# Down projections in seven-product units, with a third such step in some gate-up units, in a three-block fp32 network

**Profile.** The page is one execution under the profiler, slowest core; times in us unless marked ns, Lnnn a source line. Parts: engine busy times, 40 slices in busy tenths (PEclk is TensorE's granted clock), DMA queues, the critical chain, the costliest instruction groups (busy, mean ns, idle before and its releaser), DMA issues.

```text
span 2604.5 us, 30682 instructions
## 1 busy us (share of the span) xinstructions
PE 2571.7 (99%) x11993; PEld 2132.1 (82%) x11993; DVE 1782.9 (68%) x2043; ACT 1334.2 (51%) x1839; POOL 234.1 (9%) x290
## 2 busy tenths in 40 slices
PE   9999999999999999999999999999999999999998
PEld 7888877888888888887788888888888888888886
DVE  6876756785787478765556686787578765565656
ACT  6453355574475356644454564466447654434432
POOL 1000011200000000050033300000000033130000
PEclk9999999999999999999999999999999999999999
DMA  7552225655665566556555665665566555556664
GB/s 228 182 166 89 80 91 154 210 178 194 211 201 179 201 211 200 183 198 209 180 170 194 207 198 186 202 196 192 194 208 196 179 201 164 177 177 181 196 224 154
DMA packets 251441, 477.94 MB, mean 184 GB/s; under 512 B 19336, under 2 KB 23168, under 8 KB 250656
## 3 DMA queue, kind: packets, MB, share of 16 engines
q1 hardware_dynamic: 246064, 467.92, 55.6%
q10 hardware_dynamic: 4656, 7.15, 0.8%
q0 software_dynamic: 576, 0.90, 0.2%
HBM read 473.82 MB, written 2.10 MB: 183 GB/s over the span
## 4 chain that ended last, share of the span: by engine, by line
PE 93%; DVE 4%; ACT 1%; issue 1%; ACTq 0%; DMA 0%; SPq 0%; POOL 0%; DVEq 0%
PE ps L1283 18%; PE ps L1285 18%; PE ps L1284 18%; PE ps L1297 11%; PE ps L1296 11%; PE ps L1298 11%; DVE w_lo L1895 1%; PE ps L1041 1%; PE ps L1403 1%; DVE gs L1563 1%; PE ps L1389 1%; ACT e_s L1023 0%; PE ps L1393 0%; DVE w_lo L1891 0%; PE ps L1268 0%
## 5 line engine op out<-in xcount | busy, mean ns | idle before, releaser
L1895 DVE TENSOR_TENSOR w_lo<-raw,w_hi 128x1024 fp32r<-128x1024 f32 (+1 forms) x552 | 677.3, 1245 | 348.7 <-ACT w_hi L881 343.6
L881 ACT CAST w_hi<-raw 128x1024 fp32r<-128x1024 f32 (+1 forms) x552 | 564.5, 1045 | 454.5 <-PE ps L1285 393.1
L1283 PE MATMUL ps<-w_hi,xh 128*128 128x512 f32 (+1 forms) x1184 | 471.6, 398 | 6.2 <-DVE w_lo L1895 5.6
L907 ACT CAST w_hi<-raw 128x1024 fp32r<-128x1024 f32 x320 | 335.0, 1053 | 257.8 <-PE ps L1298 206.2
L1956 DVE TENSOR_TENSOR w_lo<-raw,w_hi 128x1024 fp32r<-128x1024 f32 x320 | 383.0, 1218 | 117.4 <-ACT w_hi L907 117.4
L1285 PE MATMUL ps<-w_hi,xl 128*128 128x512 f32 (+1 forms) x1184 | 459.8, 388 | 0.0
L1284 PE MATMUL ps<-w_lo,xh 128*128 128x512 f32 (+1 forms) x1184 | 459.3, 388 | 0.0
L1283 PE MATMUL ps<-w_hi,fh 128*128 128x512 f32 x1056 | 414.7, 393 | 1.9 <-DVE w_lo L1895 1.2
L1285 PE MATMUL ps<-w_hi,fl 128*128 128x512 f32 x1056 | 411.7, 390 | 0.0
L1284 PE MATMUL ps<-w_lo,fh 128*128 128x512 f32 x1056 | 411.5, 390 | 0.0
L1298 PE MATMUL ps<-w_hi,xl 128*128 128x512 f32 x1040 | 404.6, 389 | 0.0
(11 more groups left out here) (359 smaller groups left out, 2378.3 us busy)
## 6 DMA issues: line engine op xcount, KB each, us to landing
raw<-in_ffn_w_gate SPq DMA_DIRECT2D x176, 512.0 KB, 3.8
raw<-in_ffn_w_up SPq DMA_DIRECT2D x176, 512.0 KB, 4.7
raw<-in_ffn_w_down SPq DMA_DIRECT2D x176, 512.0 KB, 4.2
raw<-in_w_in SPq DMA_DIRECT2D x112, 512.0 KB, 3.8
raw<-in_even_w_in SPq DMA_DIRECT2D x80, 512.0 KB, 3.6
raw<-in_odd_w_in SPq DMA_DIRECT2D x64, 512.0 KB, 4.5
raw<-in_odd_w_out SPq DMA_DIRECT2D x32, 512.0 KB, 4.2
raw<-in_w_out SPq DMA_DIRECT2D x32, 512.0 KB, 4.7
```

Of the source, the lines that this page charges most:

```text
L881: act.copy(w_pair(w_hi, w2_hi, blk, k), raw[:, slot, 0:2, 0:blk.width]).then_inc(hi_ready, 1)
L907: act.copy(w_hi[:, step.at + 2 * c:step.at + 2 * c + 2, :], raw_pair(step, c)).then_inc(sw_hi, 1)
L1283: pe.matmul(acc(blk, t), hi_x[:, blk.lk0 + k, tok], hi_w, start=(k == 0), stop=False)
L1895: TT(w_pair(w_lo, w2_lo, blk, k), raw[:, slot, 0:2, 0:w], w_pair(w_hi, w2_hi, blk, k).bitcast(F32), ALU.subtract).then_inc(lo_ready, 1)
```

**Timings so far.**

- time before, median of 3: 2604.53 us (2603.8 to 2605.16)
- profiled execution: 2606.37 us, span 2604.5 us
- PE busy: 2571.7 us, 99%
- DVE busy: 1782.9 us, 68%
- ACT busy: 1334.2 us, 51%
- POOL busy: 234.1 us, 9%
- granted TensorE clock: 0.998
- chain that ended last: PE 93%, DVE 4%, ACT 1%

**Task.**

```python
def swiglu(hn, w_gate, w_up, w_down):
    return (jax.nn.silu(hn @ w_gate) * (hn @ w_up)) @ w_down

# first_block, for i in range(2):
    h = h + mixer_i(rms_norm(h, ...))
    h = h + swiglu(rms_norm(h, ffn_norm[i]), ffn_w_gate[i], ffn_w_up[i], ffn_w_down[i])
```

**Change tried.** The down projections of the first two thirds become units of the same kind as gate-up (`Down`): two per third, each 2 x 512 output columns, six steps (first third) or eight (second), with steps 0 and 4 as seven-product steps. Their activation sums are made by GpSimd from f (`sums_of_f`), split by ScalarE and VectorE; GpSimd adds the combined products to h (`merge`), VectorE the remaining banks (`c_out`). Unit 3's gate-up moves ahead of the first third's down units, so the last unit before a down third is turned in the way of the other units, without PE. Gate-up units 4, 7 and 10 have seven-product steps 0, 2 and 4 instead of 0 and 4. The last third stays as it was.

```diff
-PLACED = NPAIR - len(THIRDS)
+GATED = ((1, 4), (4, 7), (7, 11))
+PLACED = NPAIR - 1
...
-        self.sevens = (2, 4) if entry else (0, 4)
+        light = j in (GATED[1][0], GATED[2][0], NPAIR - 1)
+        self.sevens = (2, 4) if entry else (0, 2, 4) if light else (0, 4)
+        self.place_at, self.hi_at, self.lo_at = (3, 4), 6, 6
...
+class Down(Super):
...
+    def __init__(self, n, j, w, third):
+        lo, hi = THIRDS[third]
+        super().__init__(n, j, w, w, third)
+        self.down, self.lhs, self.sevens = True, "f", (0, 4)
+        self.left, self.right = [slice(BLK * (2 * j + c), BLK * (2 * j + c + 1)) for c in range(2)]
+        self.kt0 = 4 * lo
+        self.place_at, self.hi_at, self.lo_at = (3, 4), 5, 5
+        self.steps = [Step(i, i in self.sevens) for i in range(2 * (hi - lo))]
...
         for third, (lo, hi) in enumerate(THIRDS):
-            begin = max(lo, 1)
-            for i in range(begin, hi):
-                out.append(Super(n, i, gate, up, i == begin, i == hi - 1, third))
-            out.extend(Block("resid" if hi == NPAIR else "dh", j, [(down, BLK * j, BLK, 0)], BLK, nk=4 * (hi - lo),
-                             lhs="f", kt0=4 * lo, lk0=0, third=3 * n + third) for j in range(4))
+            for i in range(*GATED[third]):
+                out.append(Super(n, i, gate, up, third, i == 1, i == GATED[third][1] - 1))
+            if hi < NPAIR:
+                out.extend(Down(n, j, down, third) for j in range(2))
+                continue
+            out.extend(Block("resid", j, [(down, BLK * j, BLK, 0)], BLK, nk=4 * (hi - lo), lhs="f", kt0=4 * lo, lk0=0,
+                             third=3 * n + third) for j in range(4))
...
@@ ScalarE
+            def high_f(sb, c):
...
+                act.copy(sf_hi_of[:, c, :, :], sf_sum_of[:, c, :, :]).then_inc(sx_hi, 1)
...
+                    if sb.last and not sb.turned_by_pe and step.i == 4:
+                        high_f(sb, 0)
+                    if sb.down and sb.j == 0 and step.i == 0:
+                        high_f(sb, 1)
...
-                    if step.i == sb.sevens[1] + 1:
+                    if step.i == sb.sevens[-1] + 1:
                         act.wait_ge(m_ready, sb.at + 1)
                         act.wait_ge(f_turned, 2 * sb.n_placed)
+                        if sb.n_down:
+                            act.wait_ge(merged, 4 * sb.n_down)
                         act.copy(hb[:, 0, :], ps[:, M1, :]).then_inc(m1_copied, 1)
...
@@ TensorE
-                    k, at = 2 * step.i, step.at
+                    k, at = sb.slots[step.i] if sb.down else 2 * step.i, step.at
+                    if sb.down and sb.j == 0:
+                        pe.wait_ge(f_low, sb.placed(step.i))
...
@@ VectorE
+                if sb.down:
+                    if c == 0:
+                        dve.wait_ge(merged, 4 * sb.n_down + 4)
+                    t, bank, cut = ((0, C11, sb.left), (1, C21, sb.left), (0, C12, sb.right), (1, C22, sb.right))[c]
+                    TT(h[:, t, cut], ps[:, bank, :], h[:, t, cut], ALU.add).then_inc(c_free, 1)
+                    return
...
+            def low_f(sb, c):
...
+                TT(sf_lo_of[:, c, :, :], sf_sum_of[:, c, :, :], sf_hi_of[:, c, :, :].bitcast(F32),
+                   ALU.subtract).then_inc(sx_lo, 1)
...
@@ GpSimd
+            def sums_of_f(sb, c):
...
+                gp.wait_ge(f_low, sb.placed(sb.sevens[c]))
...
+                operand_sums(f_two, rows, f_four, lambda i: sf_sum_of[:, c, i, :], n)
...
+            def merge(sb):
...
+                gp.wait_ge(m_free, sb.at + 1)
+                for t, cut, part, op in ((0, sb.left, hb[:, 0, :], ALU.add), (1, sb.left, comb[:, 1, :], ALU.add),
+                                         (0, sb.right, comb[:, 0, :], ALU.subtract),
+                                         (1, sb.right, comb[:, 2, :], ALU.subtract)):
+                    gp.tensor_tensor(h[:, t, cut], h[:, t, cut], part, op).then_inc(merged, 1)
```

More of the change, by code:

```diff
@@ L115, with __init__, placed @@
     kind, width, lhs, by_act = "sb", BLK, "x", False
[L117 to L120, removed]
-        self.sevens = (2, 4) if entry else (0, 4)
-        self.steps = [Step(i, i in self.sevens) for i in range(KT // 2)]
+    def __init__(self, n, j, w_left, w_right, third, entry=False, last=False):
+        self.n, self.j, self.w_left, self.w_right, self.third, self.entry, self.last = (
+            n, j, w_left, w_right, third, entry, last)
+        self.down = False
+        self.left = self.right = slice(BLK * j, BLK * (j + 1))
+        self.kt0 = 0
+        self.f0 = 4 * (j - GATED[third][0] * (third > 0))
+        light = j in (GATED[1][0], GATED[2][0], NPAIR - 1)
+        self.sevens = (2, 4) if entry else (0, 2, 4) if light else (0, 4)
+        self.place_at, self.hi_at, self.lo_at = (3, 4), 6, 6
+        self.steps = [Step(i, i in self.sevens) for i in range(KT // 2)]
+class Down(Super):
[7 more added lines that the diff above has]
+        self.steps = [Step(i, i in self.sevens) for i in range(2 * (hi - lo))]
+        self.slots = [(4 * (lo + i // 2) if lo + i // 2 <= 3 else 4 * (lo + i // 2 - 4)) + 2 * (i % 2)
+                      for i in range(len(self.steps))]
+    def placed(self, i):
+        return 2 * (PLACED * self.n + THIRDS[self.third][0] + i // 2) + i % 2 + 1
 ACT_KINDS = ("z", "gate", "v", "u", "ga", "gc", "gp")
@@ L142 @@
 X_BANKS = (4, 6, 2, 4)
-PHASE = {"sb": 7, "dh": 8, "kvba": 0, "qa": 0, "conv": 0, "z": 0, "half": 6, "resid": 1, "gate": 2, "up": 2, "v": 3, "u": 3,
+PHASE = {"sb": 7, "kvba": 0, "qa": 0, "conv": 0, "z": 0, "half": 6, "resid": 1, "gate": 2, "up": 2, "v": 3, "u": 3,
          "k2": 4, "q2": 4, "v2": 4, "ga": 4, "cc": 4, "ch": 4, "cb": 4, "gc": 4, "pu": 4, "gp": 4,
@@ L194, in plan @@
     mix_t0 = mix_h0 = None
-    q = groups = sums_free = mms = n_sb = n_seven = placed = 0
+    q = n_down = groups = sums_free = mms = n_sb = n_seven = placed = 0
     raw_user = [None] * 6
@@ L202, in plan @@
             blk.at, blk.std = n_sb, std
+            blk.n_down = n_down
+            n_down += blk.down
             blk.seven0 = n_seven
@@ L227, in plan @@
             blk.n_placed = placed
-            blk.placed = not blk.last
-            placed += blk.placed
+            blk.turned_by_pe = blk.last and blk.third == len(THIRDS) - 1
+            placed += not blk.down and not blk.turned_by_pe
             n_sb += 1
             blk.n_x, blk.norm = n_x, norm
-            n_act += NT
-            n_dve += NT
+            n_act += 0 if blk.down else NT
+            n_dve += 0 if blk.down else NT
             blk.n_act, blk.n_dve = n_act, n_dve
             blk.t0, blk.h0 = t, s
-            t += 2 * blk.last
-            s += 2 * blk.last
+            t += 2 * blk.turned_by_pe
+            s += 2 * blk.turned_by_pe
             continue
@@ L373, in program @@
                                  ("fh", [P, FKT, SEQ], F32R), ("fl", [P, FKT, SEQ], F32R))
-        _, s_hi_x, s_lo_x, comb, sums, _, raw2, we_hi, we_lo, s_sum_x = overlay(
-            ("pad_s_x", [P, 12288]), ("s_hi_x", [P, 4, 4, P], F32R), ("s_lo_x", [P, 4, 4, P], F32R),
-            ("comb", [P, 3, BLK]), ("sums", [P, 3, BLK]), ("pad_s_f", [P, 4096]),
+        _, sx_hi_of, sx_lo_of, comb, sums, sf_hi_of, _, raw2, we_hi, we_lo, sf_lo_of, sf_sum_of = overlay(
+            ("pad_s_x", [P, 12288]), ("sx_hi_of", [P, 3, 4, P], F32R), ("sx_lo_of", [P, 3, 4, P], F32R),
+            ("comb", [P, 3, BLK]), ("sums", [P, 3, BLK]), ("sf_hi_of", [P, 2, 4, P], F32R), ("pad_s_f", [P, 4096]),
             ("raw2", [P, 2, 2, BLK]), ("we_hi", [P, 3, BLK], F32R), ("we_lo", [P, 3, BLK], F32R),
-            ("s_sum_x", [P, 4, 4, P]))
-        x_all = raw2[:, :, :, :].rearrange("p m r c -> p (m r) c")
+            ("sf_lo_of", [P, 2, 4, P], F32R), ("sf_sum_of", [P, 2, 4, P]))
+        _, sx_sum_of = overlay(("pad_s_s", [P, 28672]), ("sx_sum_of", [P, 3, 4, P]))
+        x_all = raw2[:, :, :, :].rearrange("p m r c -> p (m r) c")[:, 0:3, :]
         x_four = [x_all[:, :, P * i:P * (i + 1)] for i in range(4)]
+        f_two = extra[:, 4:6, :]
+        f_four = [extra[:, 4 + i // 2, P * (i % 2):P * (i % 2 + 1)] for i in range(4)]
         kTa, qaT, e_s, e_pT, _, _, qkv, S1, _, att, zs, dqT = overlay(
@@ L486, in program @@
         f_in, f_act, f_lf, f_mm, f_copied = [sem(n) for n in ("f_in", "f_act", "f_lf", "f_mm", "f_copied")]
-        fw_loaded, fw_hi_ready, fw_lo_ready, f_logit, f_rows_copied, f_rows_turned = [sem(n) for n in (
-            "fw_loaded", "fw_hi_ready", "fw_lo_ready", "f_logit", "f_rows_copied", "f_rows_turned")]
+        fw_hi_ready, fw_lo_ready, f_logit, f_rows_copied, f_rows_turned = [sem(n) for n in (
+            "fw_hi_ready", "fw_lo_ready", "f_logit", "f_rows_copied", "f_rows_turned")]
         h_scored, h_nm, h_exp, h_pt, h_ptc, h_pv, h_ya, h_yt, h_hi, h_lo = [sem(n) for n in (
@@ L509, in raw_pair, with parts, s_parts, f_sums @@
             return raw[:, 2 * step.d + c, :, :]
-        def x_parts(k, t):
```

(114 more changed lines are left out.)

18 lines of the change are left out of this document (9 added, 9 removed).

**Effect.** Change in run time: +0.7%.

The changed kernel takes 2622.99 us (2621.03 to 2623.42, four runs) against 2604.16 us: ratio 1.007, 95% interval 1.0053 to 1.0088, 18.8 us slower. The profiled execution has a span of 2621.5 us, 17.0 us more, and a mean granted clock of 0.993 instead of 0.998.

The account below looks back on a forecast made before the run. TensorE was taken to set the time, with VectorE close behind. 18.3 us saved less 15 us of waits gave about 3 us gained, put at 5 as likeliest: 2599.5 us, range 2588 to 2610.

Parts of the forecast that it names:

- The saving: On TensorE: 66 matmuls fewer, 14.8 us, and two groups of eight transposes fewer per feed-forward, 3.5 us; together 18.3 us.
- VectorE's own waits: TensorE waiting where seven-product steps stand too close for VectorE: 7.7 us per feed-forward, 15 us in all.
- GpSimd's merges should just come in time: In the down units: GpSimd's merges of the combined products into h end early enough; no wait was charged for them.
- The other way round that the prediction named: At eight down units: merges 2 to 3 us late, holding the banks' release, about +20 us of waits; some 2616 us.

**Why the prediction was wrong.**

The prediction said 2599.5 us: 18.3 us of TensorE work saved, about 15 us given back in waits for VectorE, a sum of 3 us gained, raised to 5 as the likeliest case. The kernel took 2623.0 us. The main cause is GpSimd's addition of the combined products to h, which runs beside VectorE's preparation of the next unit and slows it: with these additions cut from 512 to 8 columns and all else kept, the ratio to the kernel before went from 1.007 to 0.9998, about 19 us.

- **The saving was right.** 98 TensorE instructions went, and matmuls in undisturbed units still start 0.23 us apart. The saving of 18.3 us and the slowdown of 18.8 leave 37.1 us of losses to find; the matmuls of the units that start late (further apart than 0.227 us) lose 38.3 us in the changed kernel's trace and nothing in the trace before.

- **VectorE's own waits were about right.** The prediction gave 7.7 us per feed-forward to seven-product steps that stand too close for VectorE. With the short additions and one set of GpSimd's activation sums moved away as well, these waits are nearly alone, and the kernel took 2599.23 us against 2605.01 (0.9976): 18.3 - 5.8 is 12.5 us given back, where 15 was forecast. The places are right as well: by the late starts this run loses, in each feed-forward, 3.0 us between the two six-step down units (forecast 3.5), 1.4 after them (1.2), 1.0 in unit 4 (1.2), 0.1 in unit 7 (0.3) and 1.4 in unit 10 (1.5). So this part was not right by luck.

- **The step that failed is the sentence that GpSimd's merges should just come in time**, with every VectorE instruction beside them priced at its undisturbed pace. It asked only when GpSimd's additions of the combined products to h (the merges) end. At the first place they ended at 676.1 us, before VectorE needed h at 679.9, and TensorE's list of waits has none for them. What they did was to slow VectorE meanwhile: four weight sums took 5.65 us instead of 2.66, two low parts 3.42 instead of 2.36, 4 us in all, at the start of the second six-step down unit, where TensorE had nothing ahead; it waited 5.4 us there and as long again at the start of unit 4, in each feed-forward. By the late starts of matmuls, the waits forecast as 3.5 us between the six-step down units cost 8.0 us, and the 1.2 + 1.2 us after them and in unit 4 cost 8.7 (7.4 and 8.3 in the second feed-forward). At unit 4 GpSimd's first activation sums for the second third, which follow the additions, have a part in it: moving them away as well, with the additions already short, brought another 5.7 us (ratio 0.9998 to 0.9976). The trace shows the slowing on VectorE instructions whose two inputs are both in SBUF; additions with an input in PSUM kept 0.6 us each beside GpSimd, as in the row below, beside GpSimd's last activation sums (128x128 each, until 720.4 us): one place only, and short GpSimd instructions. In the Trainium skill, the page "SBUF — State Buffer", section "Who interferes with whom", says that a VectorE instruction with two SBUF inputs contends with a GpSimd instruction that reads SBUF, and that one with at most one, outside its two-port modes, does not; the trace agrees, with 1.67 us against 0.69 for the same sum.

```profile
719.04 1.87 DVE L1975 TENSOR_TENSOR h<-ps,h 128x512 f32<-128x512 f32 x3
```

  The kernel before already showed this price. Beside the activation sums that GpSimd makes before the first gate-up unit, three of VectorE's low parts take 9.30 us there, against 1.23 us for one alone (timelines of VectorE and of GpSimd):

```profile
482.16 9.30 DVE L1895 TENSOR_TENSOR w_lo<-raw,w_hi 128x1024 fp32r<-128x1024 f32 x3 [0.73 <-ACT w_hi L881]
485.98 2.16 POOL L2224 TENSOR_TENSOR s_sum_x<-raw 128x512 f32<-128x512 f32 x1
```

- **A second term was missing: the clock.** During the wait of 5.4 us the granted clock fell from 1.00 to 0.50, that is from 2.4 to 1.2 GHz, and the next eight to twelve matmuls started 0.43 us apart instead of 0.23. At the start of unit 4 the first matmuls after the wait of 3.88 us still ran at full pace, and the clock fell only around the wait of 1.2 us after them. That is some 2 to 3 us at each of four places, an estimate from the starts; no run separates it from the waits. In the Trainium skill, the page "TensorE: Matmul & The Clock Gate", section "What's actually happening", ties the clock to how busy TensorE has lately been; the trace agrees, with 0.50 after a wait of 5.43 us. By that rule the halved clock is a consequence of the waits and goes with them. In the 2599.23 us run, whose longest wait in these units is 1.4 us, the mean clock is 0.999.

- **The other way round that the prediction named** (2616 us, merges too late and holding the banks' release) had the right operation and the wrong mechanism: nothing came late, VectorE was slowed. Its sum does not add up either: 20 us of waits against 5 gained is about 2619.5 us from 2604.5, not 2616.

- **Position, more than the slowing itself, sets the price.** In the eight-step down units GpSimd slows VectorE nearly as much (four low parts in 7.92 us instead of 4.6), but two ordinary steps still lie ahead. With the additions cut short in the six-step units alone the kernel took 2606.74 us against 2605.01, so those four units account for about 16 of the 19 us (ratio 1.007 against 1.0007). With the second seven-product step of the six-step units moved from step 4 to step 2, the long waits went too and the kernel took 2609.35 us against 2603.97; that fits, though it also spreads VectorE's own work.

- **VectorE's amount of work is not the main cause.** Moving the additions from GpSimd to VectorE gave VectorE 32 additions of 0.6 us more, 19 us, and made the kernel 7.8 us faster than the change, 2615.21 us. It stayed slower than before (1.0043): the late starts of matmuls lose 28.6 us, against 13.8 us with short additions and the activation sums moved.

- **The third seven-product steps of units 4, 7 and 10 paid nothing.** Without them the kernel took 2622.63 us. Their 18 matmuls are 4.1 us by count; with them late starts of matmuls cost 3.9 us in units 7 and 10, and without them nothing there.

A listed wait costs more than its length (an example stands below), which is why the listed waits of the 2599.23 us run, 8.7 us in all, stand for the 12.5 us given back: by the late starts that run loses 13.8 us. What stays open is how the loss in the changed kernel divides between the waits proper and the halved clock, and whether whole additions on GpSimd, started only when TensorE has steps ahead, would keep the gain; neither was tried.

**What to carry to other kernels.**

When work is handed to GpSimd because it is idle, look at which VectorE instructions run beside it and whether they read two SBUF operands: price them at the slower pace (here 1.7 us instead of 0.7 for one sum), and ask whether the engine that sets the time has work ahead just there. Where two seven-product steps or units follow closely, look at what the preparing engine has to do in that one gap and not at its share over the span (74% here). A wait on TensorE of some microseconds can cost more than itself: with the fall of the clock the one of 5.43 us cost 8.0.

**What the runs showed of the hardware.**

Slowing by GpSimd works both ways. A 128x128 addition on GpSimd (L2295 in the changed kernel) took 0.46 us in one place and 0.91 us beside VectorE's sums; the 128x512 merge took 1.67 us a piece beside weight sums and 2.2 us beside low parts. VectorE's sums then ran 1.7 us apart instead of 0.6 to 0.7. That would fit the two engines taking turns, with 1.0 to 1.1 us for a GpSimd addition, an estimate by difference. In the run with merges of 8 columns one pair agrees: a VectorE sum that began 0.02 us after a 128x512 GpSimd addition of 1.29 us took 1.82 us.

A short wait costs TensorE more than the profile lists. TensorE's timeline in the run with the late activation sums: the listed wait is 0.70 us, but the matmul that waited starts 1.09 us after the one before it, and the next 0.34 us later, instead of 0.23 each: 0.97 us lost.

```profile
673.84 0.40 PE L1350 MATMUL ps<-w_hi,sf_lo_of 128*128 128x512 f32 x1
674.93 0.50 PE L1348 MATMUL ps<-we_hi,sf_hi_of 128*128 128x512 f32 x1 [0.70 <-DVE we_lo L2032]
675.27 0.40 PE L1349 MATMUL ps<-we_lo,sf_hi_of 128*128 128x512 f32 x1
```

The clock also fell without a long wait: in the run with merges of 8 columns three waits of 1.23, 0.37 and 0.69 us came within 4 us in the first feed-forward, and the matmuls from 710 to 715 us started 0.43 us apart. In the second feed-forward three such waits (1.23, 0.37 and 0.97 us) left the clock at 1.00. With the merges on VectorE it fell to 0.67 in the stretch from 672 to 676 us, where the longest wait is 1.51 us.
